# A diagonal matmul for the residual rows of four token tiles in the last stage of a decoder layer

## The diff under test

A matrix `alpha`, the identity times ALPHA, is built by VectorE at the start of the last stage. TensorE then multiplies it with the residual rows of tiles 0 to 3, which opens the sums in all eight banks, before it takes the first tile's expert rows. For these four tiles VectorE's residual addition is gone, and ScalarE's two passes and VectorE's first scaling pass read PSUM in its place. The banks come free later: after that scaling pass for tiles 4 to 7. Tiles 4 to 8 keep their VectorE addition.

```diff
+            alpha = sb(ctx, "alpha", [P, P])
+            g_alpha = sem(ctx, "g_alpha")
...
                 @block.tensor
                 def _(pe):
                     pe.wait_ge(g_diag, 2 * TA)
+                    pe.wait_ge(g_alpha, 1)
+                    pe.wait_ge(g_xp, 16 * TILES)
+                    for t in range(4):
+                        for half in range(2):
+                            nc.tensor.matmul(bank[2 * t + half], alpha[:, :], x1_of(t)[:, 4 * half:4 * half + 4, :], start=True, stop=False)
                     for t in range(TA):
                         r = rows(t)
                         pe.wait_ge(g_y[t % 4], 16 * (t // 4 + 1))
-                        if t >= 4:
-                            pe.wait_ge(g_res, t - 3)
+                        if 4 <= t < 8:
+                            pe.wait_ge(g_ctr, t - 3)
+                        elif t == 8:
+                            pe.wait_ge(g_res, t - 7)
                         for k in range(2):
                             for half in range(2):
...
-                                                        start=(k == 0), stop=(k == 1))
+                                                        start=(k == 0 and t >= 4), stop=(k == 1))
...
                 @block.scalar
...
-                        act.wait_ge(g_res, t + 1)
+                        if t < 4:
+                            act.wait_ge(g_f, t + 1)
+                            x = wide(psum[0:r, 1024 * t:1024 * t + 1024])
+                        else:
+                            act.wait_ge(g_res, t - 3)
...
                 @block.vector
                 def _(dve):
                     v = nc.vector
+                    v.tensor_scalar(alpha[:, :], c("ident"), ALPHA, None, ALU.mult).then_inc(g_alpha, 1)
                     dve.wait_ge(g_xp, 16 * TILES)
...
-                            v.scalar_tensor_tensor(out=x2, in0=x2, scalar=nmean[0:r2, (t - 2) % 3, :], in1=wide(vec2["ln2_g"][0:r2, :]),
+                            held = wide(psum[0:r2, 1024 * (t - 2):1024 * (t - 1)]) if t - 2 < 4 else x2
+                            v.scalar_tensor_tensor(out=x2, in0=held, scalar=nmean[0:r2, (t - 2) % 3, :], in1=wide(vec2["ln2_g"][0:r2, :]),
                                                    op0=ALU.add, op1=ALU.mult).then_inc(g_ctr, 1)
-                        if t < TA:
+                        if 4 <= t < TA:
```

## The program it belongs to

```python
def layer_norm(x, g, b):
    xf = x.astype(jnp.float32)
    mu = jnp.mean(xf, axis=-1, keepdims=True)
    var = jnp.mean(jnp.square(xf - mu), axis=-1, keepdims=True)
    y = (xf - mu) * lax.rsqrt(var + LN_EPS)
    return (y * g.astype(jnp.float32) + b.astype(jnp.float32)).astype(x.dtype)

DEEPNORM_ALPHA = (2.0 * DEPTH) ** 0.25
...
    f = hier_moe(h.reshape(B * T, D), w_group_router, w_expert_router, w_gate, w_up, w_down).reshape(B, T, D)
    x = layer_norm(DEEPNORM_ALPHA * x + gate2 * f, ln2_g, ln2_b)
```

## The kernel as it stood

| What | Value |
|---|---|
| median of three runs | 1334.96 us (1332.35 to 1336.66) |
| the profiled execution | 1337.33 us |
| its span in the trace | 1335.3 us |
| TensorE busy | 1200.5 us (90%) |
| VectorE busy | 736.8 us (55%) |
| ScalarE busy | 287.8 us (22%) |
| GpSimd busy | 340.9 us (26%) |
| mean granted clock of TensorE | 0.937 |

### Its profile

The page is one execution under the profiler, slowest core; times in us unless marked ns, Lnnn a source line. Parts: engine busy times, 40 slices in busy tenths (PEclk is TensorE's granted clock), DMA queues, the critical chain, the costliest instruction groups (busy, mean ns, idle before and its releaser), DMA issues. The chain is left out here.

```text
span 1335.3 us, 19694 instructions
## 1 busy us (share of the span) xinstructions
PE 1200.5 (90%) x7157; PEld 566.2 (42%) x7157; DVE 736.8 (55%) x1712; ACT 287.8 (22%) x646; POOL 340.9 (26%) x523
## 2 busy tenths in 40 slices
PE   3888999999999998898983399999999999999956
PEld 0543444444445665354542243444333434343422
DVE  1243797889816563789878524344344343433319
ACT  0333445553127663001010000000000000000015
POOL 0212755556950000233312011111111111120103
PEclk9878999999989998999996589999999999999978
DMA  9921222222202202644212999999999999999985
GB/s 355 294 88 38 75 71 72 77 85 83 71 13 60 72 29 74 199 146 140 89 52 101 409 406 416 411 385 363 412 417 417 416 416 416 415 415 414 414 337 207
DMA packets 99165, 312.84 MB, mean 234 GB/s; under 512 B 14775, under 2 KB 45699, under 8 KB 78554
## 3 DMA queue, kind: packets, MB, share of 16 engines
q1 hardware_dynamic: 89658, 277.11, 54.0%
q10 hardware_dynamic: 2304, 16.78, 3.8%
q0 software_dynamic: 7104, 17.67, 3.4%
HBM read 290.30 MB, written 27.42 MB: 238 GB/s over the span
## 5 line engine op out<-in xcount | busy, mean ns | idle before, releaser
L1937 PE MATMUL psum<-wgu,xgT 128*32 128x256 f32 (+1 forms) x2592 | 322.7, 470 | 1.8 <-DVE xgT L2159 1.4
L692 PE MATMUL psum<-w_sb,mixT 128*128 128x512 f32 x512 | 227.0, 596 | 0.0
L1937 PEld LDWEIGHTS psum<-wgu,xgT 128*32 128x32 f32 (+1 forms) x2592 | 123.5, 122 | 193.3 <-issue 154.6
L1947 PE MATMUL psum<-wd,hidT 128*32 128x256 f32 (+1 forms) x1296 | 166.3, 469 | 0.9 <-DMA wd<-in_w_down_dram 0.9
L2214 DVE TENSOR_TENSOR hid<-silu,psum 128x256 f32<-128x256 f32 (+1 forms) x57 | 20.8, 365 | 257.1 <-ACT silu L2128 257.1
L692 PEld LDWEIGHTS psum<-w_sb,mixT 128*128 128x128 f32 x512 | 94.7, 190 | 120.6 <-issue 107.9
L2012 POOL DMA_INDIRECT ys_dram<-yy,rowidx x57 | 56.6, 992 | 326.3 <-DVE yy L2182 326.3
L2128 ACT ACTIVATE silu<-psum 128x256 f32<-128x256 f32 (+1 forms) x57 | 19.3, 339 | 492.5 <-PE psum L1937 492.5
L1456 PE MATMUL psum<-w_o,mixT 128*128 128x512 f32 x256 | 116.3, 609 | 1.1 <-PEq L1160 1.1
L985 DVE TENSOR_SCALAR_CACHE_REDUCE above<-bias,cand 128x384 int8<-128x384 f32 (+3 forms) x128 | 108.2, 846 | 4.6
L1947 PEld LDWEIGHTS psum<-wd,hidT 128*32 128x32 f32 (+1 forms) x1296 | 59.1, 121 | 90.3 <-issue 73.0
(11 more groups left out here) (382 smaller groups left out, 1472.0 us busy)
## 6 DMA issues: line engine op xcount, KB each, us to landing
wgu<-in_w_gate_dram SPq DMA_DIRECT2D x64, 1024.0 KB, 20.1
wgu<-in_w_up_dram SPq DMA_DIRECT2D x64, 1024.0 KB, 22.8
wd<-in_w_down_dram SPq DMA_DIRECT2D x64, 1024.0 KB, 19.7
ada_b<-in_w_ada_dram ACTq DMA_DIRECT2D x16, 1024.0 KB, 4.9
ada_a<-in_w_ada_dram SPq DMA_DIRECT2D x4, 2048.0 KB, 14.8
w_sb<-in_w_in_dram SPq DMA_DIRECT2D x4, 2048.0 KB, 14.0
y<-ys_dram SPq DMA_DIRECT2D x8, 1024.0 KB, 6.8
mixT<-in_x_prompt_t_dram SPq DMA_DIRECT2D x8, 512.0 KB, 7.5
```

The costliest lines, as they stand in the source:

```text
L692: last = nc.tensor.matmul(bank[2 + n % 2], mixT[:, k, t * P:(t + 1) * P], w_sb[:, k, n0:n0 + 512], start=(k == 0), stop=(k == DC - 1))
L1937: last = nc.tensor.matmul(out[m * j:m * j + m, 0:8 * m], xT[:, k, at:at + m], cols[:, j, :, :, :], start=(k == 0), stop=(k == DC - 1))
L1947: last = nc.tensor.matmul(out[m * j:m * j + m, 0:w], hidT[:, t, k, 0:m], wd[b][:, k, w * j:w * j + w], start=(k == 0), stop=(k == KD - 1))
```

## Timing with the edit

The edit cost 0.51% of the run time.

The change makes the kernel slower: 1340.78 us against 1333.96 us, medians of 20 runs each, a ratio of 1.0051 (95% interval 1.0038 to 1.0064), or 6.8 us.

A forecast was written before the change was run, and what follows sets the result against it. Both TensorE and VectorE were taken to limit the last stage, TensorE leading. Matmuls 6.9 us and alpha wait 0.2 us put the last sums 7.1 us later: 1335 + 7 = 1342 us, 8 times in 10 between 1339.5 and 1344.5 us.

The forecast's parts named there:

- The term for the matmuls: Last stage, TensorE: 16 added records push as many expert records behind the slow phase, 16 x 0.43 = 6.9 us.
- the slow phase would keep its length: Start of TensorE's last-stage stretch: first 6 us at a granted clock of 0.53, with displaced expert records running after it.
- VectorE's 4.8 us: First four tiles of the last stage: four additions fewer, 4 x 1.21 = 4.8 us, where VectorE would wait for TensorE.
- The banks came free in time: Last stage: the first scaling pass follows the third tile's matmuls, freeing banks a tile ahead of need.
- starting value: Whole kernel before the change: taken as 1335 us, to which 7 us was added.
- The 7 us: End of the last stage: work behind the last tile's sums, unchanged, ends about 7 us later.
- the last tile's sums: End of TensorE's last-stage stretch: these sums come 7.1 us later.
- the wait for alpha: Head of the last stage: TensorE's wait for the alpha matrix adds about 0.2 us, an estimate.
- The rival's gain: Idle 14.06 us before last stage hides matmuls, VectorE's 4.8 us partly shows: about 1333 us; over 0.3% faster 0.03, within 0.11.

## Afterwards

### Why the prediction was right, and where it was off

**The cost is 16 matmul records ahead of everything in the last stage.** The change takes residual additions from VectorE and gives TensorE eight float32 matmuls of 128 x 512. TensorE sets when the stage's sums are there: from its first matmul it works without a gap, 34.1 us before the change and 40.9 us after, and VectorE takes up the last tile within 0.5 us of its end. The 6.8 us between the two stretches are the 6.8 us between the measured medians, 1333.96 and 1340.78 us. Adding eight such matmuls to the old kernel, with nothing taken from VectorE, gave the same 40.9 us and a ratio of 1.004 (1.002 to 1.006); the new kernel without these matmuls, whose result lacks four tiles' residual rows, took 1333.64 us, a ratio of 0.999 (0.998 to 1.001).

**The term for the matmuls was right.** The forecast priced 16 records at the full-clock pitch of 0.43 us, 6.9 us, though about half of them run slowly. The granted clock was 0.50, the lower of the two levels (1.2 GHz), in the first microseconds after an idle time of 14 us, and then 1.00 (2.4 GHz). The slow phase ended as long after TensorE's start with the added records as without (5.87 and 5.95 us), so what the added records push back runs at the full clock. Measured: 6.79 us. That the slow phase would keep its length was taken over from the old trace without a reason; it held in all four traces in which TensorE had idled for 14 us (5.84 to 6.09 us). The Trainium skill (FP8 and Floating Point Precision, TensorE Precision Notes) says that true float32 goes through the array in four passes; the trace agrees, in that one such matmul, two records, takes 0.86 us, four times the 0.216 us that the Trainium skill (TensorE: Matmul & The Clock Gate, Back-to-back issue gap) has for the gap of one isolated matmul of 512 columns at the full clock, and not four times the 0.131 us that the same section of the Trainium skill has for a sustained stream (0.52 us, an estimate from the Trainium skill's figure).

**VectorE's 4.8 us were worth 0.2 us in the traces, close to the nothing that was forecast.** All four additions that fall away belong to tiles for which VectorE waits in the new kernel: it idled 20.59 us before its first scaling pass and 0.55 and 0.83 us before the next two. From the fifth tile on it has its old three operations per tile, without a gap, every 3.52 us against TensorE's 3.44 us. In the old kernel it ran so from the third tile on and ended 0.47 us behind TensorE; in the new one it starts so two tiles later and ends 0.28 us behind. With nine additions (old kernel plus matmuls) and with five (the change) the stage takes the same 60.7 us from the issue of the first expert-row load.

**The banks came free in time, as forecast.** The first scaling pass, which now frees the first two banks, ended at 1305.44 + 1.28 = 1306.72 us, and TensorE's matmuls for the fifth tile follow those for the fourth, whose results VectorE saw at 1308.60 us. TensorE shows no gap in its 88 records.

**The total was 1.2 us too large, mostly by its starting value.** The forecast of 1342 us is 1335 us, the median of three runs of the old kernel, and 7 us; the median of twenty runs is 1333.96 us, 1.0 us lower. The 7 us were little off: the last tile's sums were put 7.1 us later and came 6.9 us later, and the stage grew by 6.7 us. Of the small terms, the wait for alpha was put at 0.2 us and showed as 6.70 - 6.60 = 0.1 us, and VectorE's lag behind TensorE was taken as unchanged and fell by 0.2 us.

**The rival's gain is not borne out, even where the matmuls can hide.** The strongest way to the other side was that the matmuls would hide in the 14 us of TensorE's idle time ahead of the stage and VectorE's relief show in part, for 1333 us, 2 us less than the old kernel's 1335 us. In the change they cannot, because they stand in a block that starts when every engine has left the one before. Moved into the idle time they did hide for the most part, and the kernel took 1334.37 us, a ratio of 0.9998 (0.9981 to 1.0015). This interval does not exclude a gain of 2 us, but the trace shows no more than the 0.2 us by which VectorE's lag is smaller there too. The idle time was not open from its beginning: the residual rows, issued before the expert rows, landed 4.4 us before TensorE would otherwise start (2.24 us after the load's issue against 6.60 us). The rest of the matmuls, 8.86 us in all, ran past the block's old end. In that trace the stage is 1.9 us longer than before the change, not shorter.

### What to carry to other kernels

In this stage an addition moved from VectorE into PSUM could pay only as far as VectorE was behind TensorE. The shares of the whole span did not tell this (VectorE had 55% and TensorE 90%), nor did a full busy share, as both engines had no gap from the third tile on. What told it was the distance between TensorE's last matmul and VectorE's taking up of its result, 0.47 us, and that the additions taken away lay in the first tiles, where the new kernel's VectorE waits. So read both from the trace, for just that stretch. A float32 matmul of 128 x 512 by a diagonal costs 0.86 us of TensorE at the full clock; two of them, 1.72 us, stand against the 1.21 us in which VectorE adds 128 x 1024. Work that is to fill an engine's idle time needs its data there as well as a place in the program ahead of the block's end.

### What was not expected of the hardware

The slow phase of TensorE's clock is not of one length. These are weight loads of TensorE in the kernel after, from its first in the stage, around the change of pace (start, us, idle before):

```profile
1284.93 0.50 PEld L2311 LDWEIGHTS psum<-x_p,alpha 128*128 128x128 f32 x2 [14.43 <-issue]
...
1290.21 0.34 PEld L2311 LDWEIGHTS psum<-x_p,alpha 128*128 128x128 f32 x1 [0.52 <-issue]
1290.80 0.19 PEld L2311 LDWEIGHTS psum<-x_p,alpha 128*128 128x128 f32 x1 [0.25 <-issue]
```

And these of the kernel with the matmuls ahead of the stage:

```profile
1283.50 0.50 PEld L2123 LDWEIGHTS psum<-x_p,lanes 128*128 128x128 f32 x2 [9.80 <-issue]
...
1286.23 0.34 PEld L2123 LDWEIGHTS psum<-x_p,lanes 128*128 128x128 f32 x1 [0.52 <-issue]
1287.08 0.19 PEld L2123 LDWEIGHTS psum<-x_p,lanes 128*128 128x128 f32 x1 [0.52 <-issue]
```

A load falls from 0.34 to 0.19 us 5.87 us after the first in the one and 3.58 us after it in the other, with the same matmuls behind it. The Trainium skill (TensorE: Matmul & The Clock Gate, Part 1) says that the number of slow matmuls differs from run to run of one kernel and advises against fitting a model to one count. These two traces do not show that, as they are of two kernels, which idled 14.4 and 9.8 us before; that the idle time makes the difference is not shown either. The four kernels here with 14 us of idle time before, one trace each, had nearly the same slow phase, 5.84 to 6.09 us.

One GpSimd operation on 128 x 1 elements, which takes 0.19 us for most tiles, takes 4.32 us for the eighth tile in every kernel here. These rows are of the kernel after, GpSimd's operation for the seventh and the eighth tile and VectorE's operations around the latter:

```profile
1324.26 0.19 POOL L2300 TENSOR_SCALAR rstd<-rstd 128x1 f32<-128x1 f32 x1 [2.70 <-ACT dev L2342]
...
1327.78 4.32 POOL L2300 TENSOR_SCALAR rstd<-rstd 128x1 f32<-128x1 f32 x1 [2.69 <-ACT dev L2342]
1328.45 1.21 DVE L2370 SCALAR_TENSOR_TENSOR x_s<-x_s,fx 32x1024 f32<-32x1024 f32 x1
1329.58 1.27 DVE L2376 SCALAR_TENSOR_TENSOR yo<-x_p,rstd,v2ln_b 128x1024 f32<-128x1024 f32 x1
...
1330.78 1.27 DVE L2364 SCALAR_TENSOR_TENSOR x_p<-x_p,nmean,v2ln_g 128x1024 f32<-128x1024 f32 x1
...
1332.19 0.55 POOL L2302 TENSOR_TENSOR rstd<-rstd,const 128x1 f32<-128x1 f32 x1
...
1332.83 1.28 DVE L2376 SCALAR_TENSOR_TENSOR yo<-x_p,rstd,v2ln_b 128x1024 f32<-128x1024 f32 x1 [0.78 <-DVE x_p L2364]
```

It ends at 1332.10 us, with the last of a row of VectorE operations (to 1332.05 us) none of which reads PSUM. The Trainium skill (GPSIMD Engine Reference, Specifications) says that GpSimd shares its SBUF interfaces with VectorE and contends with VectorE instructions that have two SBUF inputs; the rows agree with it, but no run here took such an operation away to show the cause. It plays no part in the difference, being the same before and after. But it lies on the chain that ended last in every kernel here: VectorE's next operation needs GpSimd's result and idles for 0.78 us ahead of it, so up to that much of each kernel's time may hang on it, which no run tested.
